# One TensorE visit per attention unit, its values two units late and copied out by ScalarE, in a two-layer hybrid step

## The chip, the cores and the metric

The kernel runs on one core of a Trainium2 chip. TensorE (PE) multiplies, VectorE (DVE) and ScalarE (ACT) work on what it leaves in PSUM, GpSimd (POOL) and SyncE (SP) only issue DMAs here. The metric is the device time of one execution in microseconds; each kernel is timed several times and the median counts. Times of single instructions come from one profiled execution.

## The reference

Two layers run over 128 context tokens and 256 latent tokens, 2048 wide, in float32. Layer 0 has windowed attention (12 query heads, 4 key/value heads of 128) beside a Fourier mix, layer 1 has pooling beside spatial gating.

```python
mod = jax.nn.silu(cond) @ w_ada[l] + b_ada[l]
shift, scale, gate = jnp.split(mod[:, None, :], 3, axis=-1)
h = rmsnorm(x, norm_pre[l]) * (1 + scale) + shift
proj = h @ w_in[l]                                   # 5120 columns
...
o = jnp.concatenate([jax.nn.silu(g_a) * o_a, jax.nn.silu(g_b) * fourier_mix(u_b)], axis=-1)
...
x = x + gate * rmsnorm(o @ w_out[l], norm_post[l])
```

`o_a` is a softmax over keys and a learned sink, then a product with the values. A context tile sees 128 keys, each of the two latent tiles sees 384 (two latent tiles, partly masked, and 128 cached keys).

## The kernel before, in words

The 384 tokens are three tiles of 128. All projections are cut into 28 chunks of 512 output columns, 14 per layer. A chunk has 16 steps, one per 128 rows of the weight; a step is nine 128x512 matmuls (`k_step`, L866 to L868), three per tile: each float32 operand is split into a high and a low part (`h_op`; `w_hi`, `w_lo`), and high x high, high x low and low x high are summed. ScalarE makes `w_hi` of two steps in one copy (L1082) and VectorE subtracts it to get `w_lo` (L1334), both about three steps ahead, at odd steps, behind everything else that stands at that step.

Everything that is no projection is a side product: TensorE does it between two steps, at a place that a timetable written out in `timetable()` gives (chunk, step). A stretch of side products between two steps is called a visit here. Side products write to two PSUM banks in turn, `bank6` and `bank7`: the list of all side products is dealt out to the two banks alternately. Before it writes, a side product waits until the one before it **in its own bank** has been read and freed (`side_free`). Each engine walks through the same timetable in order, so an instruction that waits holds up all that stands behind it on its engine.

Chunks 0 to 2 (values, keys, first queries) are the opening. Chunk 3 and 4 are the other queries, 5 to 7 gate columns of the attention, 8 and 9 belong to the Fourier mix, 10 to 13 are the output projection of layer 0. Attention is done in 36 units (query group, token tile, head), one unit per two steps, from chunk 3, step 4 to chunk 7. A unit has three side products:

- `scores`: query x keys (one matmul for a context tile, two for a latent one). VectorE adds the mask (L1567), takes the row maximum (L1568) and makes the negative maximum (L1570); ScalarE takes the exponential with a row sum (L1184) and by that frees the bank.
- `turn_p`: TensorE transposes the probabilities (one or three 128x128 blocks, L991), ScalarE copies them to SBUF (L1177).
- `pv`: turned probabilities x values (L1001, one or three matmuls); VectorE copies the 128x128 result to `mixed` (L1576).

Into the same stretch the timetable puts: `turn` (rotated queries are transposed, L970), after VectorE has rotated a tile (four tensor operations from L1403, and the same DVE queue holds the maxima); `ada` (16 small matmuls for the scale of layer 1, L921) and `ada_cols` (four transposes of its result, L929); and on VectorE the `dot` entries (L1339), 128x2048 multiply-and-sum of a streamed weight tile with a condition row, two per tile: 32 for the gate of layer 0 and 32 for the shift of layer 1. At the first three steps of chunks 6, 7 and 8 the gate chunk before is emptied: ScalarE applies Silu to each tile (L1207), VectorE multiplies (L1610). Silu and Exp need different tables of ScalarE, so a table load stands at each change between them.

At the start ScalarE issues two small loads of the condition vectors (L1298, L1299), waits for both, applies Silu to both and then takes the squares for the first norm. The second one, `cond_fl`, is later written to DRAM (`cond_save`) and read back for the `dot` entries.

Of the kernel before, what the change touches and what calls it, by code (L numbers as in the profile page):

```python
# [30 lines left out]
P = 128  # L31
D = 2048
TOKS = 3
# [70 lines left out]
DOT_BLOCKS = [(GATE_BLOCK[0], FIRST, 10, 26, 10), (SHIFT_BLOCK, FIRST + 5, 15, 19, 10)]  # L104
DOT_TILES = [(b[0], j) for b in DOT_BLOCKS for j in range(KT)]
NTH_TILE = {x: n for n, x in enumerate(DOT_TILES)}
DOT_SLOTS = 2
LATE_LOADS = KT
KEPT, SPILLED = 0, (1, 2)
# [42 lines left out]
def timetable():  # L152
# [12 lines left out]
    def first(n, *entry):  # L165
        put(*OPENING[n], *entry)
# [17 lines left out]
    first(3, "cond_save")  # L184
# [57 lines left out]
    turns = []  # L242
# [37 lines left out]
    for c_, s_, c, t in turns:  # L280
        put(c_, s_, "turn", c, t)
    for u in range(HEADS * TOKS):
        put(FIRST, begin + 2 * u, "scores", u)
# [21 lines left out]
    for m, c, s, step, per in DOT_BLOCKS:  # L305
        for j in range(KT):
            for n_cond in range(2):
                put(c, s + step * (2 * j + n_cond) // per, "dot", m, j, n_cond)
        put(c, s + step * 2 * KT // per + 1, "mods", m)
# [11 lines left out]

SIDE = {"first_ada", "first_cols", "h", "h_a", "h_b", "ada", "ada_cols", "gate_turn", "turn", "turn_p", "pv", "scores", "o", "dft_ctx", "dft_lat",
# [14 lines left out]
def hybrid_step(nc, x_prompt, x_sample, cond_cols, cond_flat, ada_first, first_cols, ada_tiles, ada_groups, ada_halves,  # L337
# [59 lines left out]
    with ExitStack() as ctx:  # L397
# [123 lines left out]
        sgu_in = sem("sgu_in")  # L521
        cond_saved = sem("cond_saved")
# [202 lines left out]
        def _(pool):  # L725
# [30 lines left out]
            pool.dma_start(first_c[:, :, :], first_cols).then_inc(first_in, 16)  # L756
            pool.dma_start(mod_c[:, :, :], mod_cols).then_inc(mod_in, 16)
# [21 lines left out]
            wait_full(pool, "pv", len(units) - 1)  # L779
# [22 lines left out]
        def _(pe):  # L802
# [78 lines left out]
            def side_product(e):  # L881
# [89 lines left out]
                elif what == "scores":  # L971
                    g, t, i = units[e[1]]
                    h = 4 * g + i
                    kv = h // Q_PER_KV

                    wait_free(pe, "turn", first_q + g, t)
                    for s in range(1 if t == 0 else TOKS):
                        wait_free(pe, "turn", roped_chunks[0], s)
                    q = qk_t[:, h, t * P:(t + 1) * P]
                    if t == 0:  # L980
                        last = pe.matmul(out[:, 0:P], q, qk_t[:, HEADS + kv, 0:P], start=True, stop=True)
                    else:
                        pe.wait_ge(attn_in, 16 * 5)
                        pe.matmul(out[:, 0:2 * P], q, qk_t[:, HEADS + kv, P:NT], start=True, stop=True)  # L984
                        last = pe.matmul(out[:, 2 * P:NT], q, cache_k_sb[:, kv, :], start=True, stop=True)
                elif what == "turn_p":
                    u = e[1]

                    wait_free(pe, "scores", u)
                    for s in range(1 if units[u][1] == 0 else TOKS):  # L990
                        last = pe.transpose(out[:, s * P:(s + 1) * P], probs[:, s * P:(s + 1) * P], ident[:, :])  # L991
                elif what == "pv":
                    u = e[1]
                    g, t, i = units[u]
                    kv = (4 * g + i) // Q_PER_KV
                    wait_free(pe, "turn_p", u)
                    wait_acc(pe, v_chunk, TOKS - 1)
                    vs = slice(kv * HD, (kv + 1) * HD)
                    values = [v_nat[:, 0, vs]] if t == 0 else [v_nat[:, 1, vs], v_nat[:, 2, vs], cache_v_sb[:, vs]]
                    for s, v in enumerate(values):  # L1000
                        last = pe.matmul(out[:, 0:HD], probs_t[:, s * P:(s + 1) * P], v,  # L1001
                                         start=s == 0, stop=s == len(values) - 1)
# [62 lines left out]
        def _(act):  # L1065
# [54 lines left out]

            def part(e):
                what = e[0]
                if what == "cond_save":

                    act.wait_ge(cond_ready, 3)
# [52 lines left out]
                elif what == "scores":  # L1178
                    u = e[1]
                    n = P if units[u][1] == 0 else NT  # L1180
# [3 lines left out]
                    freed(act.activation(probs[:, 0:n], side_bank(e)[:, 0:n], ACT.Exp, bias=neg_max[:, u:u + 1],  # L1184
                                         scale=SCALE, accum_out=row_sum[:, u:u + 1]), e)
# [5 lines left out]
                elif what == "evac":  # L1191
# [18 lines left out]
                    elif kind in ("v", "ub", "uc"):  # L1210
                        wait_chunk(act, c)
                        if kind == "ub" and t == 0:

                            wait_full(act, "pv", len(units) - 1)
                            act.wait_ge(v_stored, 16)
# [83 lines left out]
            act.dma_start(cond_fl[:, :], cond_flat).then_inc(cond_landed, 16)  # L1299
            act.wait_ge(cond_landed, 32)  # L1300
# [4 lines left out]
            act.activation(cond_fl[:, :], cond_fl[:, :], ACT.Silu).then_inc(cond_ready, 1)  # L1305
# [14 lines left out]
        def _(dve):  # L1320
# [88 lines left out]
            def part(e):  # L1409
# [145 lines left out]
                elif what == "scores":  # L1555
# [16 lines left out]
                elif what == "pv":  # L1572
                    g, t, i = units[e[1]]
                    h = 4 * g + i
# [279 lines left out]
```

## Time and profile before

| | us |
|---|---|
| median of 3 runs | 1136.75 (1134.54 to 1136.89) |
| the profiled execution | 1135.78 |
| its span in the trace | 1134.0 |
| PE busy in the span | 1102.7 |
| DVE busy | 697.0 |
| ACT busy | 415.6 |

The span runs from the first to the last traced instruction; the execution is 1.8 us longer. Matmul ends are modelled, so the start-to-start distance of matmuls is the safer number. PEclk is the granted clock of TensorE as a share of its full 2.4 GHz; 0.50 is 1.2 GHz. In the timeline a row gives start, duration, engine, line, operation and tiles, how many instructions it merges, and in brackets how long the engine had been idle and what ended that.

### The profile page before, as it was taken

How to read it: one execution, taken by the hardware profiler on the slowest of the kernel's cores; microseconds unless marked ns; L12 is line 12 of the kernel's file. 1: busy time of each engine (PE TensorE's matmuls, PEld its weight loads, DVE VectorE, ACT ScalarE, POOL GpSimd, SP SyncE). 2: the span in 40 equal slices, each digit the busy share in tenths (PEclk: the TensorE clock that was granted, in tenths of full speed). 3: DMA queues.
4: the chain of work that ended last, by engine and by line, in shares of the span. 5: the costliest groups of instructions: out<-in, count | busy, mean ns of one | idle time of the engine just before them, and what ended most of it. 6: DMA issues, size and time to landing. Idle time of an engine off the chain costs nothing.

```text
span 1134.0 us, 13582 instructions
## 1 busy us (share of the span) xinstructions
PE 1102.7 (97%) x5360; PEld 879.7 (78%) x5360; DVE 697.0 (61%) x1031; ACT 415.6 (37%) x652; POOL 32.7 (3%) x64
## 2 busy tenths in 40 slices
PE   5999999999999999999999899999999999999997
PEld 3566677787877887788888788888888888888885
DVE  3444455878777687689874664566756765343335
ACT  4333333333445343233333872223343323243332
POOL 0000010000000000000020000000000000000000
PEclk8999999999999999999999899999999999999999
DMA  8988875656455467567786133546355655434423
GB/s 358 387 337 327 291 261 236 235 193 224 178 192 232 171 260 314 227 238 255 290 312 242 46 140 124 183 177 221 137 199 186 223 176 195 153 137 157 135 88 112
DMA packets 39440, 242.29 MB, mean 214 GB/s; under 512 B 4912, under 2 KB 5008, under 8 KB 13392
## 3 DMA queue, kind: packets, MB, share of 16 engines
q1 hardware_dynamic: 29232, 190.85, 44.7%
q0 software_dynamic: 7312, 46.28, 11.2%
q10 hardware_dynamic: 2832, 4.28, 1.3%
q8 instruction: 43, 0.70, 0.2%
q14 instruction: 21, 0.17, 0.0%
HBM read 237.67 MB, written 3.72 MB: 213 GB/s over the span
## 4 chain that ended last, share of the span: by engine, by line
PE 91%; DVE 4%; DMA 3%; ACT 2%; issue 1%; DVEq 0%; SPq 0%; ACTq 0%
PE bank L866 26%; PE bank L868 25%; PE bank L867 25%; DMA raw_first<-in_ada_first 2%; PE bank L900 2%; PE bank L1001 2%; PE bank L921 1%; PE bank L1043 1%; PE bank L984 1%; PE bank L945 1%; PE bank L960 1%; DVE w_lo L1334 1%; PE bank L991 1%; DMA cond_fl<-in_cond_flat 1%; DVE x L1374 1%; PE bank L820 1%
## 5 line engine op out<-in xcount | busy, mean ns | idle before, releaser
L866 PE MATMUL bank<-w_hi,h_op 128*128 128x512 f32 x1116 | 456.0, 409 | 2.6 <-DVE h_op L1537 2.5
L868 PE MATMUL bank<-w_hi,h_op 128*128 128x512 f32 x1116 | 437.9, 392 | 0.0
L867 PE MATMUL bank<-w_lo,h_op 128*128 128x512 f32 x1116 | 436.9, 391 | 0.0
L1334 DVE TENSOR_TENSOR w_lo<-raw,w_hi 128x1024 fp32r<-128x1024 f32 x224 | 273.9, 1224 | 193.1 <-ACT w_hi L1082 192.9
L1082 ACT ACTIVATE w_hi<-raw 128x1024 fp32r<-128x1024 f32 x224 | 235.1, 1054 | 262.4 <-PE bank L868 248.0
L866 PEld LDWEIGHTS bank<-w_hi,h_op 128*128 128x128 f32 x1116 | 210.8, 189 | 63.2 <-issue 22.7
L868 PEld LDWEIGHTS bank<-w_hi,h_op 128*128 128x128 f32 x1116 | 210.2, 188 | 45.8
L867 PEld LDWEIGHTS bank<-w_lo,h_op 128*128 128x128 f32 x1116 | 210.9, 189 | 38.9
L866 PE MATMUL bank<-w_hi,o_low 128*128 128x512 f32 x192 | 75.8, 395 | 0.3 <-DVE w_lo L1334 0.3
L868 PE MATMUL bank<-w_hi,o_low 128*128 128x512 f32 x192 | 74.9, 390 | 0.0
L867 PE MATMUL bank<-w_lo,o_low 128*128 128x512 f32 x192 | 74.8, 389 | 0.0
L1339 DVE SCALAR_TENSOR_TENSOR dot_raw<-dot_raw,cond_sb 128x2048 f32<-128x2048 f32 x32 | 73.1, 2284 | 0.0
L1138 ACT ACTIVATE silu<-bank,shift_t,scale_t 128x128 f32<-128x128 f32 (+1 forms) x58 | 26.4, 505 | 69.3 <-PE bank L945 69.3
L866 PEld LDWEIGHTS bank<-w_hi,o_low 128*128 128x128 f32 x192 | 36.1, 188 | 7.6 <-DVE w_lo L1334 0.5
L868 PEld LDWEIGHTS bank<-w_hi,o_low 128*128 128x128 f32 x192 | 36.0, 188 | 7.6
L867 PEld LDWEIGHTS bank<-w_lo,o_low 128*128 128x128 f32 x192 | 36.1, 188 | 7.1
L1177 ACT ACTIVATE probs_t<-bank 128x384 f32<-128x384 f32 (+1 forms) x36 | 15.1, 419 | 71.5 <-PE bank L991 71.5
L1339 DVE SCALAR_TENSOR_TENSOR late_junk<-raw,cond_half 128x1024 bf16<-128x1024 f32 x32 | 39.0, 1220 | 1.4 <-DMA cond_half<-cond_rows 1.4
L1339 DVE SCALAR_TENSOR_TENSOR raw<-raw,cond_half 128x1024 f32<-128x1024 f32 x32 | 39.0, 1219 | 0.0
L1537 DVE TENSOR_TENSOR h_op<-silu,h_op 128x384 fp32r<-128x384 f32 x29 | 16.2, 558 | 35.8 <-ACT h_op L1142 35.6
L1184 ACT ACTIVATE probs<-bank,neg_max 128x384 f32<-128x384 f32 (+1 forms) x36 | 18.4, 510 | 51.3 <-DVE neg_max L1570 51.2
L1339 DVE SCALAR_TENSOR_TENSOR mixed<-dot_raw,cond_sb 128x2048 bf16<-128x2048 f32 x16 | 36.5, 2279 | 0.4 <-DMA cond_sb<-cond_rows 0.4
(198 smaller groups left out, 869.0 us busy)
## 6 DMA issues: line engine op xcount, KB each, us to landing
raw<-in_w_in SPq DMA_DIRECT2D x68, 1024.0 KB, 5.0
dot_raw<-in_ada_tiles POOLq DMA_DIRECT2D x32, 1024.0 KB, 5.1
raw<-in_w_out SPq DMA_DIRECT2D x32, 1024.0 KB, 5.1
raw_first<-in_ada_first SPq DMA_DIRECT2D x25, 1024.0 KB, 9.2
raw<-in_ada_groups SPq DMA_DIRECT2D x16, 1024.0 KB, 6.6
raw<-in_ada_halves SPq DMA_DIRECT2D x16, 1024.0 KB, 4.8
raw<-in_w_in SPq DMA_DIRECT2D x24, 512.0 KB, 7.3
dot_raw<-in_ada_first SPq DMA_DIRECT2D x7, 1024.0 KB, 7.1
```

The lines of the kernel that those rows point to most:

```text
L866: pe.matmul(out, operand(layer, kind, 0, k, t), hi, start=k == begin, stop=False)
L867: pe.matmul(out, operand(layer, kind, 0, k, t), lo, start=False, stop=False)
L868: last = pe.matmul(out, operand(layer, kind, 1, k, t), hi, start=False, stop=k == end)
L900: last = pe.matmul(out[32 * j:32 * j + 32, 0:n_], cond[:, ks * part + k_, :], slot[:, n_ * k_:n_ * (k_ + 1)], start=part == 0 and k_ < 4, ...
L1001: last = pe.matmul(out[:, 0:HD], probs_t[:, s * P:(s + 1) * P], v, start=s == 0, stop=s == len(values) - 1)
L1082: act.activation(w_hi[:, half % WRING, :, :].rearrange("p k n -> p (k n)"), src, ACT.Copy)\
L1138: last = act.activation(full[:, lo_:hi_], side_bank(e)[:, lo_:hi_], ACT.Identity, bias=shift_t[:, k, c_:c_ + 1], scale=scale_t[:, k, c_:c_ ...
L1177: freed(act.activation(probs_t[:, 0:n], side_bank(e)[:, 0:n], ACT.Copy), e)
L1184: freed(act.activation(probs[:, 0:n], side_bank(e)[:, 0:n], ACT.Exp, bias=neg_max[:, u:u + 1], scale=SCALE, accum_out=row_sum[:, u:u + 1]), e)
L1334: dve.tensor_tensor(w_lo[:, half % WRING, :, :].rearrange("p k n -> p (k n)"), src, hi, ALU.subtract)\
L1339: return dve.scalar_tensor_tensor(out=product, in0=tile, scalar=1.0, in1=cond_row, op0=ALU.mult, op1=ALU.mult, accum_out=total)
L1537: dve.tensor_tensor(h_op[:, 1, k, :], h_full[k % 2], h_op[:, 0, k, :].bitcast(F32), ALU.subtract)\
```

## The change

The timetable has one entry `attend` n per two steps, and 38 of them. In one side product, into one bank, it computes the values of unit n-2 (into columns 384 to 511) and then the scores of unit n (into columns 0 to 383). The transposes of unit n-1 follow it in the same visit. The `pv` entries at odd steps are gone. ScalarE's `exp` of unit n is an entry of its own behind the copy of the turned probabilities; behind the exponential ScalarE also copies the values of unit n-2 out (`keep_values`), and only that frees the bank. VectorE's copy of the values is gone. The 64 `dot` entries stand at other steps: the gate's at even steps behind the maximum, and none at steps 0 to 3 of chunks 6, 7 and 8. `cond_fl` is loaded by GpSimd's queue instead of ScalarE's, its Silu stands in the opening, and the load of `mod_c` waits until the first operand is ready.

```diff
-DOT_BLOCKS = [(GATE_BLOCK[0], FIRST, 10, 26, 10), (SHIFT_BLOCK, FIRST + 5, 15, 19, 10)]
+GATE_AT = [(FIRST, s) for s in (10, 12, 14)]
...
+SHIFT_AT = [(FIRST + 6, 3 + 17 * n // 10) for n in range(2 * KT)]
...
+VALUES_LAG = 2
...
-    first(3, "cond_save")
+    first(3, "cond_silu")
+    first(5, "cond_save")
...
-    for u in range(HEADS * TOKS):
-        put(FIRST, begin + 2 * u + 2, "turn_p", u)
-        put(FIRST, begin + 2 * u + 3, "pv", u)
...
-    for u in range(HEADS * TOKS):
-        put(FIRST, begin + 2 * u, "scores", u)
+    for n in range(HEADS * TOKS + VALUES_LAG):
+        put(FIRST, begin + 2 * n, "attend", n)
+        if 0 < n <= HEADS * TOKS:
+            put(FIRST, begin + 2 * n, "turn_p", n - 1)
+        if n < HEADS * TOKS:
+            put(FIRST, begin + 2 * n, "exp", n)
...
+            pool.dma_start(cond_fl[:, :], cond_flat).then_inc(cond_fl_in, 16)
+            wait_h(pool, 0, 0)
             pool.dma_start(mod_c[:, :, :], mod_cols).then_inc(mod_in, 16)
...
+                elif what == "attend":
+                    if e[1] >= VALUES_LAG:
+                        u = e[1] - VALUES_LAG
+                        g, t, i = units[u]
+                        kv = (4 * g + i) // Q_PER_KV
+                        wait_free(pe, "turn_p", u)
+                        wait_acc(pe, v_chunk, TOKS - 1)
+                        vs = slice(kv * HD, (kv + 1) * HD)
+                        values = [v_nat[:, 0, vs]] if t == 0 else [v_nat[:, 1, vs], v_nat[:, 2, vs], cache_v_sb[:, vs]]
+                        for s, v in enumerate(values):
+                            last = pe.matmul(out[:, NT:NT + HD], probs_t[:, s * P:(s + 1) * P], v,
+                                             start=s == 0, stop=s == len(values) - 1)
+                    if e[1] < len(units):
...
+            def keep_values(e):
+
+                g, t, i = units[e[1] - VALUES_LAG]
+                h = 4 * g + i
+                return act.activation(mixed[:, t, h * HD:(h + 1) * HD], side_bank(e)[:, NT:NT + HD], ACT.Copy)
...
-                    freed(act.activation(probs[:, 0:n], side_bank(e)[:, 0:n], ACT.Exp, bias=neg_max[:, u:u + 1],
-                                         scale=SCALE, accum_out=row_sum[:, u:u + 1]), e)
+                    last = act.activation(probs[:, 0:n], side_bank(scores)[:, 0:n], ACT.Exp, bias=neg_max[:, u:u + 1],
+                                          scale=SCALE, accum_out=row_sum[:, u:u + 1])
+                    if u >= VALUES_LAG:
+                        last = keep_values(scores)
+                    freed(last, scores)
...
-            act.dma_start(cond_fl[:, :], cond_flat).then_inc(cond_landed, 16)
-            act.wait_ge(cond_landed, 32)
+            act.wait_ge(cond_landed, 16)
...
-                elif what == "pv":
-                    g, t, i = units[e[1]]
-                    h = 4 * g + i
-                    wait_full(dve, *e)
-                    freed(dve.tensor_copy(mixed[:, t, h * HD:(h + 1) * HD], side_bank(e)[:, 0:HD]), e)
```

Place one is the visit behind step 6 of chunk 4, on TensorE: the third rotated tile of chunk 3 and `ada_cols` 0 fall together there. L866 to L868 are a step's matmuls, L991 the transposes of probabilities, L984 and L985 scores, L929 `ada_cols`. Before:

```order
L868 MATMUL bank5<-w_hi_61,h_op_54 128x512
L991 MATMUL bank7<-ident_63,probs_98 128x128 x3
L984 MATMUL bank6<-qk_t_55 128x256
L985 MATMUL bank6<-cache_k_sb_94,qk_t_55 128x128
L929 MATMUL bank7<-ident_63,ada_row_77 128x128 x4
L866 MATMUL bank3<-w_hi_61,h_op_54 128x512
```

Now, with L988 the values, L1004 and L1005 the scores, L1011 the transposes of probabilities and L936 `ada_cols`:

```order
L875 MATMUL bank5<-w_hi_61,h_op_54 128x512
L988 MATMUL bank7<-v_nat_93,probs_t_99 128x128 x2
L988 MATMUL bank7<-cache_v_sb_95,probs_t_99 128x128
L1004 MATMUL bank7<-qk_t_55 128x256
L1005 MATMUL bank7<-cache_k_sb_94,qk_t_55 128x128
L1011 MATMUL bank6<-ident_63,probs_98 128x128 x3
L936 MATMUL bank7<-ident_63,ada_row_77 128x128 x4
L873 MATMUL bank3<-w_hi_61,h_op_54 128x512
```

Before, `ada_cols` stood in the bank of the transposes; now it stands in the bank of the scores of the same visit. The values that followed one step later (in the bank of the scores, then) have moved in front of the scores.

Place two is steps 0 to 2 of chunk 6, where gate chunk 5 is emptied and `ada_cols` 1 stands, which has moved to the bank of the scores in the same way. On ScalarE, before (L1207 Silu of a tile and its table, L1177 copy of turned probabilities, L1184 exponential and its table, L1082 `w_hi`):

```order
L1207 ACT_TABLE_LOAD
L1207 ACTIVATE silu_79<-bank0 128x512
L1177 ACTIVATE probs_t_99<-bank7 128x384
L1184 ACT_TABLE_LOAD
L1184 ACTIVATE probs_98,row_sum_84<-bank6,neg_max_83 128x384
L1207 ACT_TABLE_LOAD
L1207 ACTIVATE silu_79<-bank1 128x512
L1082 ACTIVATE w_hi_61<-raw_60 128x1024
L1207 ACTIVATE silu_79<-bank2 128x512
L1177 ACTIVATE probs_t_99<-bank6 128x384
L1184 ACT_TABLE_LOAD
L1184 ACTIVATE probs_98,row_sum_84<-bank7,neg_max_83 128x384
```

Now (L1233 Silu, L1195 copy of turned probabilities, L1207 exponential, L1134 copy of the values, L1091 `w_hi`):

```order
L1233 ACT_TABLE_LOAD
L1233 ACTIVATE silu_79<-bank0 128x512
L1195 ACTIVATE probs_t_99<-bank7 128x384
L1207 ACT_TABLE_LOAD
L1207 ACTIVATE probs_98,row_sum_84<-bank6,neg_max_83 128x384
L1134 ACTIVATE mixed_53<-bank6 128x128
L1233 ACT_TABLE_LOAD
L1233 ACTIVATE silu_79<-bank1 128x512
L1091 ACTIVATE w_hi_61<-raw_60 128x1024
L1233 ACTIVATE silu_79<-bank2 128x512
L1195 ACTIVATE probs_t_99<-bank7 128x384
L1207 ACT_TABLE_LOAD
```

The order of tables is the same; a copy of the values stands behind each exponential.

On VectorE at the same place, before (L1610 the gate's multiplies, L1567 mask, L1568 maximum, L1570 its negative, L1576 copy of values, L1339 a `dot`, L1334 `w_lo`):

```order
L1610 SCALAR_TENSOR_TENSOR mixed_53<-mixed_53,inv_sum_86,silu_79 128x128 x4
L1567 TENSOR_TENSOR bank6<-bank6,mask_sb_97 128x128
L1568 TENSOR_REDUCE row_max_82<-bank6 128x1
L1570 TENSOR_SCALAR neg_max_83<-row_max_82,neg_sinks_81 128x1
L1610 SCALAR_TENSOR_TENSOR mixed_53<-mixed_53,inv_sum_86,silu_79 128x128 x4
L1576 COPY mixed_53<-bank7 128x128
L1339 SCALAR_TENSOR_TENSOR dot_raw2_76,mods_67<-dot_raw2_76,cond_sb_50 128x2048
L1334 TENSOR_TENSOR w_lo_62<-raw_60,w_hi_61 128x1024
L1610 SCALAR_TENSOR_TENSOR mixed_53<-mixed_53,inv_sum_86,silu_79 128x128 x4
L1567 TENSOR_TENSOR bank7<-bank7,mask_sb_97 128x128
```

Now:

```order
L1631 SCALAR_TENSOR_TENSOR mixed_53<-mixed_53,inv_sum_86,silu_79 128x128 x4
L1593 TENSOR_TENSOR bank6<-bank6,mask_sb_97 128x128
L1594 TENSOR_REDUCE row_max_82<-bank6 128x1
L1596 TENSOR_SCALAR neg_max_83<-row_max_82,neg_sinks_81 128x1
L1631 SCALAR_TENSOR_TENSOR mixed_53<-mixed_53,inv_sum_86,silu_79 128x128 x4
L1358 TENSOR_TENSOR w_lo_62<-raw_60,w_hi_61 128x1024
L1631 SCALAR_TENSOR_TENSOR mixed_53<-mixed_53,inv_sum_86,silu_79 128x128 x4
L1593 TENSOR_TENSOR bank6<-bank6,mask_sb_97 128x128
```

The copy of the values and the `dot` are gone from between the two maxima.

## Rows read from the trace of the kernel before

**Rows 1.** The page, busy time of each engine in the span.
```profile
PE 1102.7 (97%) x5360; PEld 879.7 (78%) x5360; DVE 697.0 (61%) x1031; ACT 415.6 (37%) x652; POOL 32.7 (3%) x64
```
**Rows 2.** Waits of PE, 165 to 405 us: total us, times, longest us.
```profile
PE bank L1001 <- ACT probs L1184: 3.0, 2, 2.7
```
**Rows 3.** Groups by line and shape, 160 to 520 us: busy us, mean ns.
```profile
L1177 ACT ACTIVATE probs_t<-bank 128x128 f32<-128x128 f32 x12 | 3.3, 277 | 26.6 <-PE bank L991 26.6
...
L1339 DVE SCALAR_TENSOR_TENSOR dot_raw<-dot_raw,cond_sb 128x2048 f32<-128x2048 f32 x24 | 54.7, 2281 | 0.0
...
L1576 DVE COPY mixed<-bank 128x128 f32<-128x128 f32 x36 | 10.4, 289 | 25.3 <-PE bank L1001 25.3
```
**Rows 4.** Timeline of two undisturbed latent units, 299 to 308 us.
```profile
299.38 0.60 PE L984 MATMUL bank<-qk_t 128*128 128x256 f32 x2
...
304.86 0.49 PE L991 MATMUL bank<-ident,probs 128*128 128x128 f32 x3
...
305.18 0.60 PE L984 MATMUL bank<-qk_t 128*128 128x256 f32 x2
305.38 0.49 ACT L1177 ACTIVATE probs_t<-bank 128x384 f32<-128x384 f32 x1 [1.86 <-PE bank L991]
...
307.21 0.59 ACT L1184 ACTIVATE probs<-bank,neg_max 128x384 f32<-128x384 f32 x1 [1.34 <-DVE neg_max L1570]
```
**Rows 5.** Timeline at place one, 229 to 239 us.
```profile
230.86 0.60 PE L970 MATMUL bank<-ident,roped 128*128 128x128 f32 x4
...
231.89 0.48 PE L866 MATMUL bank<-w_hi,h_op 128*128 128x512 f32 x1
...
234.03 0.49 PE L991 MATMUL bank<-ident,probs 128*128 128x128 f32 x3
...
237.38 0.58 ACT L1184 ACTIVATE probs<-bank,neg_max 128x384 f32<-128x384 f32 x1 [2.33 <-DVE neg_max L1570]
...
238.10 0.71 PE L1001 MATMUL bank<-v_nat,probs_t 128*128 128x128 f32 x4 [0.28 <-ACT probs L1184]
...
238.79 0.48 PE L866 MATMUL bank<-w_hi,h_op 128*128 128x512 f32 x1
```
**Rows 6.** Timeline at place two, 306 to 332 us.
```profile
308.67 1.92 PE L921 MATMUL bank<-raw,cond 128*32 128x512 f32 x16
310.53 0.50 PE L866 MATMUL bank<-w_hi,h_op 128*128 128x512 f32 x1
...
313.23 0.49 ACT L1177 ACTIVATE probs_t<-bank 128x384 f32<-128x384 f32 x1 [2.49 <-PE bank L991]
...
315.06 0.58 ACT L1184 ACTIVATE probs<-bank,neg_max 128x384 f32<-128x384 f32 x1
...
315.75 1.28 ACT L1207 ACT_TABLE_LOAD   x1
...
323.32 0.30 DVE L1567 TENSOR_TENSOR bank<-bank,mask_sb 128x128 f32<-128x128 f32 x1
...
324.49 0.58 ACT L1184 ACTIVATE probs<-bank,neg_max 128x384 f32<-128x384 f32 x1 [3.68 <-DVE neg_max L1570]
...
325.22 0.71 PE L1001 MATMUL bank<-v_nat,probs_t 128*128 128x128 f32 x4 [2.74 <-ACT probs L1184]
```
**Rows 7.** Windows: width, busy time of each engine, then PEclk, DMA share, GB/s.
```profile
322.20:325.20 3.00, 0.28 (x2) 0.00 (x0) 2.29 (x9) 0.71 (x3) 0.00 (x0) 1.00 0.74 254
627.00:630.60 3.60, 0.84 (x7) 0.87 (x8) 3.56 (x8) 3.38 (x8) 0.00 (x0) 1.00 0.00 0
630.60:637.40 6.80, 6.37 (x21) 4.97 (x19) 1.75 (x6) 3.02 (x9) 0.00 (x0) 0.50 0.00 1
```
**Rows 8.** Timeline of the start: ScalarE, PE, VectorE.
```profile
9.24 0.35 ACT L1304 ACTIVATE cond<-cond_in 128x32 f32<-128x32 f32 x2 [6.23 <-DMA cond_fl<-in_cond_flat]
...
16.54 1.93 PE L900 MATMUL bank<-raw_first,cond 128*32 128x256 f32 x16 [1.33 <-DMA raw_first<-in_ada_first]
...
18.94 0.42 DVE L1436 COPY rows<-bank 128x256 f32<-128x256 f32 x1
```

More of the change, by code:

```diff
@@ L304, in timetable @@
         put(FIRST, 5 + 14 * (2 * g + 1) + 3, "ada_cols", g)
[L305 to L309, printed above, removed]
+    for m, dots_at in DOT_BLOCKS:
+        assert len(dots_at) == 2 * KT
+        for n, (c, s) in enumerate(dots_at):
+            put(c, s, "dot", m, n // 2, n % 2)
+        put(c, s + 1, "mods", m)
     for i in range(LATE_LOADS):
@@ L318, in timetable @@
     return at
-SIDE = {"first_ada", "first_cols", "h", "h_a", "h_b", "ada", "ada_cols", "gate_turn", "turn", "turn_p", "pv", "scores", "o", "dft_ctx", "dft_lat",
+SIDE = {"first_ada", "first_cols", "h", "h_a", "h_b", "ada", "ada_cols", "gate_turn", "turn", "turn_p", "attend", "o", "dft_ctx", "dft_lat",
         "dft_ch", "pool", "pool_mix", "mix"}
@@ L970, in side_product @@
                         last = pe.transpose(out[:, h * P:(h + 1) * P], src[:, h * P:(h + 1) * P], ident[:, :])
[L971 to L985 removed]
+                elif what == "attend":
[11 more added lines that the diff above has]
+                    if e[1] < len(units):
+                        u = e[1]
+                        g, t, i = units[u]
+                        h = 4 * g + i
+                        kv = h // Q_PER_KV
+                        wait_free(pe, "turn", first_q + g, t)
+                        for s in range(1 if t == 0 else TOKS):
+                            wait_free(pe, "turn", roped_chunks[0], s)
+                        q = qk_t[:, h, t * P:(t + 1) * P]
+                        if t == 0:
+                            last = pe.matmul(out[:, 0:P], q, qk_t[:, HEADS + kv, 0:P], start=True, stop=True)
+                        else:
+                            pe.wait_ge(attn_in, 16 * 5)
+                            pe.matmul(out[:, 0:2 * P], q, qk_t[:, HEADS + kv, P:NT], start=True, stop=True)
+                            last = pe.matmul(out[:, 2 * P:NT], q, cache_k_sb[:, kv, :], start=True, stop=True)
@@ L986, in side_product @@
                 elif what == "turn_p":
                     u = e[1]
-                    wait_free(pe, "scores", u)
+                    wait_free(pe, "attend", u)
                     for s in range(1 if units[u][1] == 0 else TOKS):
                         last = pe.transpose(out[:, s * P:(s + 1) * P], probs[:, s * P:(s + 1) * P], ident[:, :])
-                elif what == "pv":
[L993 to L1002, printed above, removed]
@@ L1554, in part @@
                                             ALU.subtract), e)
-                elif what == "scores":
+                elif what == "attend":
+                    if e[1] >= len(units):
+                        return
                     u = e[1]
```

35 lines of the change are left out of this document (21 added, 14 removed).

## The prediction

> **What bounds the kernel now.** I read the page first: PE is busy 97% of the span and no other engine more than 61% [rows 1]. So a microsecond counts only if TensorE waits less or does less. The list of PE's waits in the attention stretch shows one group of any size, the values product L1001 held by ScalarE's exponential, 3.0 us, of which one wait is 2.7 [rows 2]. The timeline then shows what a unit needs between its scores and the moment its bank is free, and the two places where that is late. The 2.7 us lie at place two [rows 6], most of the rest at place one [rows 5]. The sum below goes by step starts, which count a wait in full.
>
> **The chain of a unit.** Let S be the start of a latent unit's scores. In an undisturbed unit the exponential starts at S + 2.03 (305.18 to 307.21) [rows 4]. From its start until ScalarE does something new, with its row sum read out, pass 0.69 us (315.06 to 315.75) [rows 6]. So far the bank is free at about S + 2.7; the change adds a 128x128 copy out of PSUM, 0.28 us by the copy of the same shape on the same engine [rows 3]: S + 3.0. The operations that leave VectorE, 36 copies of 0.29 us, together 10.4 us [rows 3], lie on an engine that is idle 39% of the time [rows 1]; on TensorE's path they are worth nothing by themselves.
>
> On TensorE the pieces are: transposes of a latent unit 0.32 (304.86 to 305.18) [rows 4]; scores ahead of another product about 0.65, an estimate from the merged row's 0.60 for the first two and a third product behind; values about 0.66 (0.69 with the step behind it, 238.10 to 238.79) [rows 5]; a step behind a visit 2.14 (231.89 to 234.03) [rows 5], one without about 2.05.
>
> An attention product at the next even step arrives at S + 0.65 + 0.32 + 2.14 + 2.05 = S + 5.2, well after S + 3.0. A `turn` or `ada` at the odd step, which now always stands in the bank of the scores, arrives at S + 3.1: just in time, if VectorE and ScalarE were on time. A third product in the same visit arrives at S + 1.0 and has to wait for the whole chain. The new order shows two of these, `ada_cols` 0 and 1; `ada_cols` 2 comes behind the last scores and finds its bank free.
>
> **Place one (chunk 4, step 6).** Let T be the start of the second turn, 230.86 [rows 5]. ScalarE copies it, makes `w_hi`, VectorE makes `w_lo`, rotates the third tile and only then takes the maximum; the exponential starts at T + 6.52 (237.38) [rows 5]. The change touches nothing in this string. So the bank is free at T + 6.52 + 0.69 + 0.28 = T + 7.5. TensorE gets to `ada_cols` at T + 0.44 (four transposes) + 2.14 + 0.66 + 0.65 + 0.32 = T + 4.2: a wait of 3.3 us. With `ada_cols` 0.4 and a step 2.1 the following step starts at T + 10.0. Before, that step started at 238.79 = T + 7.93, its wait included [rows 5]. That is 2.1 later, and one set of values, 0.66, is still to come: **+2.7** (bounds +1.8, if the string is a us earlier than in the rows, and +3.3).
>
> **Place two (chunk 6, steps 0 to 2).** Let A be the end of chunk 5's last step; before, its values and then `ada` (308.67) followed, so A = 307.92. Now `ada` starts at A, the steps resume at A + 1.86 (308.67 to 310.53) [rows 6], the visit starts at A + 4.0, its transposes at A + 5.3. ScalarE's copy starts 0.52 later (304.86 to 305.38) [rows 4], at A + 5.9; the exponential 1.83 behind that, table load included (313.23 to 315.06) [rows 6], A + 7.7; Silu's table 0.69 + 0.28 later, A + 8.7. From that load to the next mask passed 7.57 us (315.75 to 323.32) [rows 6]; a `dot` of 2.28, of which 2.2 count start to start, and a copy of about 0.2 fall out [rows 3]: 5.2, so the mask is at A + 13.9. The exponential follows 1.17 later (323.32 to 324.49) [rows 6], the bank is free at A + 16.0. TensorE gets there after two visits and steps 49 and 50 counted from chunk 3: A + 5.3 + 0.25 + 2.14 + 2.05 = A + 9.8, + 0.66 + 0.65 + 0.32 = A + 11.4. A wait of 4.6 us, where 2.7 was. With 0.4 and 2.1 the next step starts at A + 18.5; before it was 325.22 + 0.69 = A + 18.0 [rows 6]. One set of values is owed: +0.5 + 0.66 = **+1.1** (bounds -0.5 and +2).
>
> **The small ones.** Eleven `turn` or `ada` products within attention arrive with 0.1 us to spare; the waits there now and the ones before (Rows 2's remainder and others too short for the list) I set equal: **0** (bounds -1.0, all old ones gone, and +3.3, 0.3 at each). One visit less per unit spares TensorE a return to the steps; no row shows that price alone. It is bounded by 0 and by a sixth of a matmul's start-to-start (2.14 / 9 = 0.24), 0.04 x 36 = 1.5; I take **-0.9**. The `dot` entries are the same in number and length; in chunks 10 to 12 they come slightly denser, beside the output projection's VectorE work: **0** (bounds -0.5 and +0.6).
>
> **The start.** ScalarE waits for `cond_fl` until 9.24 [rows 8]. Without it the norm ends earlier, but the first condition product waits for a weight DMA at 16.54 and runs until 18.47; only VectorE's copy behind it, at 18.94 because the norm still runs, can move [rows 8]: **-0.4** (bounds 0 and -1.6, if the next weights also come earlier). The Silu of `cond_fl` and one table load move into the opening, where ScalarE idles several us between its operations; cost 0, at worst 1.5.
>
> **The clock.** The wait of place two before, PE busy 0.28 of 3.00 us, kept the granted clock at 1.00; a stretch of 3.60 us with 0.84 busy between the layers was followed by 6.80 us at 0.50, that is 1.2 instead of 2.4 GHz [rows 7]. The new waits, 3.3 and 4.6 us of nothing at all, lie between and beyond these. A fall that is as long as that one costs at most half of 6.8 = 3.4 us, less by what TensorE still waits in it or if it recovers sooner: 1.5 to 3.4, I take 2.3. At 0.85 for the longer wait and 0.45 for the shorter that is 1.3 falls: **+2.9** (bounds 0 and +6.8).
>
> The Trainium skill (TensorE: Matmul & The Clock Gate, HAM oscillation) tells of matmul bursts parted by waits, where each long enough wait sends the array back to half rate and the warm-up is paid again. By that rule the two waits are worse than their length; the rows at the layer change agree (1.00, then 0.50), the 3.00 us wait does not contradict it.
>
> The skill's page ScalarE: Activation LUTs (What ACT_TABLE_LOAD costs) counts about 2.66 us for a switch of table sets, load and drain. By that, place two with its two switches on the path would come some 2.8 us later than above. The trace has 1.28 for the load and the next operation 0.01 to 0.04 us behind it; the measurement decides.
>
> **Sum.** On the profiled execution, 1135.8 (0.9 under the median of the runs, inside their spread): 2.7 + 1.1 - 0.9 - 0.4 = +2.5 without the clock, + 2.9 = +5.4. I predict 1141.
>
> **Rivals.**
> 1. *The waits come, the clock stays.* For it: it stayed in the 3.00 us wait [rows 7]. Against: 4.6 is longer than anything it withstood here. 1135.8 + 2.5 = 1138.3, or 1137 with the small waits at their good end.
> 2. *Faster: the new order relieves VectorE enough.* The old waits of about 3.3 us at the two places, 0.9 for visits, 0.4 at the start and 1 of small waits go, and no new ones come: 1135.8 - 5.6 = 1130. It decides at place one: if the bank is free before T + 4.2 instead of T + 7.5. For it: copies and `dot` entries leave the queue ahead of the maxima. Against: the string at place one is `w_hi`, `w_lo` and rotation, none of which moves.
> 3. *Worse: both waits drop the clock for the full stretch, and odd-step products wait too.* 1135.8 + 2.5 + 6.8 + 1 = 1146. Against: some of a low stretch falls into the wait itself.
>
> **How the numbers follow.** A measurement of this kernel tells about 0.2%, 2.3 us, from no change. Forecast 0.60 (its own range 1138.5 to 1144.5), rival 1 0.22, rival 2 0.12, rival 3 0.06. Slower than 1139.0: nearly all of forecast and rival 3 and a little of rival 1, 0.65; rival 1 mostly within, with the forecast's lower edge, 0.22; faster 0.13. The range leaves out rival 2's core and rival 3's: 1134.5 to 1145.
>
> **What the profile after would show.** Right: PE idle some 3 us ahead of L936 at chunk 4 and some 4.5 at chunk 6, ended by ScalarE's copy L1134; the old waits of the values gone; PEclk at 0.50 in a slice behind one of them. The first step of the opening starts 0.4 earlier than before. Wrong: no wait ahead of L936, or a clock of 1.00 throughout attention, or waits of 0.5 and more at the `turn` and `ada` products of odd steps.

## The result and the profile after

The changed kernel takes 1142.72 us (median of 4, 1141.45 to 1143.84) against 1136.13 for the kernel before; the ratio is 1.0053, with a 95% interval of 1.0038 to 1.0069. It is slower, by about what was forecast (1141). The sum behind the forecast was only partly right, though: a loss of nearly 5 us was missing from it, and other terms that came out lower made up for it.

The profiled execution of the changed kernel took 1141.45 us, its span is 1139.6. The list of PE's waits over the whole span (total us, times, longest us):

```profile
PE bank L936 <- ACT mixed L1134: 7.2, 2, 4.2
PE bank L886 <- DMA ident<-in_identity: 7.0, 1, 7.0
PE bank L907 <- DMA raw_first<-in_ada_first: 3.8, 4, 2.5
PE bank L960 <- DVE diag L1726: 3.4, 2, 2.9
PE bank L1016 <- DMA dft_sb<-in_dft: 2.9, 1, 2.9
```

The waits for `ident`, `raw_first` and `diag` are in the kernel before as well. Two entries are new. L936 is `ada_cols`, held by ScalarE's copy of the values, at two places; it replaces the values' own wait of [rows 2]. L1016 is the first Fourier product, held by the DMA of its matrices. No term of the prediction speaks of that one.

Place one in the timeline (start, duration, engine, line, operation; the bracket is idle time and what ended it), which answers to [rows 5]:

```profile
229.23 0.60 PE L977 MATMUL bank<-ident,roped 128*128 128x128 f32 x4
...
233.08 0.49 PE L1011 MATMUL bank<-ident,probs 128*128 128x128 f32 x3
...
235.75 0.58 ACT L1207 ACTIVATE probs<-bank,neg_max 128x384 f32<-128x384 f32 x1 [1.65 <-DVE neg_max L1596]
...
236.32 0.27 ACT L1134 ACTIVATE mixed<-bank 128x128 f32<-128x128 f32 x1
...
236.64 0.66 PE L936 MATMUL bank<-ident,ada_row 128*128 128x128 f32 x4 [3.06 <-ACT mixed L1134]
```

With T = 229.23 the exponential starts at T + 6.52, the bank is free at T + 7.4, and TensorE is there behind its transposes at T + 4.2. Place two, which answers to [rows 6]:

```profile
308.56 1.92 PE L928 MATMUL bank<-raw,cond 128*32 128x512 f32 x16
...
314.97 1.28 ACT L1207 ACT_TABLE_LOAD   x1
...
316.27 0.58 ACT L1207 ACTIVATE probs<-bank,neg_max 128x384 f32<-128x384 f32 x1
...
319.70 0.49 PE L1011 MATMUL bank<-ident,probs 128*128 128x128 f32 x3
...
323.46 0.58 ACT L1207 ACTIVATE probs<-bank,neg_max 128x384 f32<-128x384 f32 x1 [1.33 <-DVE neg_max L1596]
...
324.35 1.12 PE L936 MATMUL bank<-ident,ada_row 128*128 128x128 f32 x4 [4.16 <-ACT mixed L1134]
```

The four transposes of `ada_cols` last 1.12 here and 0.66 at place one: the clock. The windows of the same kernel show it (width, busy time of PE, PEld, DVE, ACT, POOL, then PEclk, DMA share, GB/s), as in [rows 7]:

```profile
236.00:237.00 1.00, 0.36 (x3) 0.37 (x4) 0.00 (x0) 1.00 (x4) 0.00 (x0) 1.00 0.04 16
237.00:238.00 1.00, 1.00 (x7) 0.88 (x6) 0.63 (x2) 0.53 (x1) 0.00 (x0) 1.00 0.00 0
...
324.00:325.00 1.00, 0.65 (x3) 0.65 (x4) 0.00 (x0) 1.00 (x4) 0.00 (x0) 0.50 0.00 0
...
326.00:327.00 1.00, 1.00 (x4) 0.71 (x4) 0.83 (x1) 0.00 (x0) 0.00 (x0) 0.50 0.00 0
...
454.00:456.00 2.00, 0.02 (x1) 0.00 (x0) 0.00 (x0) 0.00 (x0) 0.00 (x0) 1.00 0.94 386
...
457.00:458.00 1.00, 1.00 (x3) 0.82 (x4) 0.00 (x0) 0.00 (x0) 0.00 (x0) 0.50 0.00 0
```

Behind the wait of place one the clock stays at 2.4 GHz; at the end of those of place two and of the Fourier product it falls to 1.2.

Where the time went is read from step starts, the start of the first matmul of a step (chunk.step), in the two profiled executions:

| step | before | after | after - before | stretch | change |
|---|---|---|---|---|---|
| 3.4 | 178.99 | 177.72 | -1.27 | the opening | -1.27 |
| 4.6 | 231.89 | 229.59 | -2.30 | attention up to place one | -1.03 |
| 4.8 | 238.79 | 239.20 | +0.41 | place one | +2.71 |
| 6.2 | 316.35 | 316.34 | -0.01 | between the places | -0.42 |
| 6.4 | 325.91 | 328.26 | +2.35 | place two | +2.36 |
| 8.0 | 405.84 | 408.00 | +2.16 | rest of attention | -0.19 |
| 9.3 | 449.66 | 451.82 | +2.16 | chunk 8 | 0 |
| 9.5 | 454.87 | 461.74 | +6.87 | first Fourier product | +4.71 |
| 14.0 | 632.23 | 638.88 | +6.65 | chunks 9 to 13 | -0.22 |
| 14.2 | 640.36 | 646.04 | +5.68 | change of layers | -0.97 |
| near the end of 27 | 1123.93 | 1129.66 | +5.73 | layer 1 | +0.05 |

The largest single entry is the Fourier product. GpSimd's timeline of the changed kernel, and of the kernel before, tells why:

```profile
437.75 0.53 POOL L741 DMA_DIRECT2D dot_raw<-in_ada_tiles  x1 [8.62 <-DVE dot_raw L1363]
444.45 0.53 POOL L741 DMA_DIRECT2D dot_raw<-in_ada_tiles  x1 [6.17 <-DVE dot_raw L1363]
444.96 0.53 POOL L787 DMA_DIRECT2D dft_sb<-in_dft  x1
```
```profile
435.59 0.53 POOL L736 DMA_DIRECT2D dot_raw<-in_ada_tiles  x1 [11.04 <-DVE dot_raw L1339]
436.11 0.53 POOL L780 DMA_DIRECT2D dft_sb<-in_dft  x1
```

The load of the Fourier matrices (`dft_sb`) stands in GpSimd's queue behind the load of a `dot` tile, and that one waits until VectorE has done with the last gate tile, whose buffer it takes. The new steps put the last gate entry at chunk 8 step 14, where the old ones had it at step 10. So the Fourier load is issued 8.9 us later. It also takes 11.8 us to land instead of 8.3. When it is issued now, three loads of 1 MB of SyncE's queue are still under way (issued at 438.6, 439.0 and 439.5, landed at 445.4, 447.9 and 452.2); before, the next loads of that queue were issued behind it, from 436.5 on. Before, it landed at 444.4, 7 us early; now TensorE is ready for it at 454.0 and waits until 456.87. The later issue alone would not have cost a wait here: with 8.3 us the load would have landed at 453.3.

### The profile page after: what moved, and what is told of

It is laid out like the page before. It is cut to its first block, busy times and chain, and to the rows that moved or that the text cites. A ratio compares the mean times of both kernels' runs of the same rounds, so it can differ in the third digit from the quotient of the medians.

```text
span 1139.6 us, 13559 instructions
## 1 busy us (share of the span) xinstructions
PE 1102.9 (97%) x5360; PEld 880.8 (77%) x5360; DVE 689.2 (60%) x995; ACT 422.9 (37%) x689; POOL 33.3 (3%) x65
## 4 chain that ended last, share of the span: by engine, by line
PE 89%; DVE 4%; DMA 4%; ACT 2%; issue 1%; SPq 0%; DVEq 0%; POOL 0%; ACTq 0%
PE bank L873 25%; PE bank L875 25%; PE bank L874 25%; DMA raw_first<-in_ada_first 3%; PE bank L907 2%; PE bank L988 1%; PE bank L928 1%; DMA dft_sb<-in_dft 1%; DVE w_lo L1358 1%; PE bank L1052 1%; PE bank L967 1%; PE bank L1004 1%; PE bank L952 1%; PE bank L1011 1%; DVE x L1398 1%
## 5 line engine op out<-in xcount | busy, mean ns | idle before, releaser
L1091 ACT ACTIVATE w_hi<-raw 128x1024 fp32r<-128x1024 f32 x224 | 235.3, 1056 | 262.2 <-PE bank L875 244.3
L1195 ACT ACTIVATE probs_t<-bank 128x384 f32<-128x384 f32 (+1 forms) x36 | 15.1, 420 | 93.6 <-PE bank L1011 93.5
L1363 DVE SCALAR_TENSOR_TENSOR shift_junk<-dot_raw,cond_sb 128x2048 bf16<-128x2048 f32 x16 | 36.7, 2294 | 0.0
```

The costliest lines, as they stand in the source:

```text
L1091: act.activation(w_hi[:, half % WRING, :, :].rearrange("p k n -> p (k n)"), src, ACT.Copy)\
L1195: freed(act.activation(probs_t[:, 0:n], side_bank(e)[:, 0:n], ACT.Copy), e)
L1363: return dve.scalar_tensor_tensor(out=product, in0=tile, scalar=1.0, in1=cond_row, op0=ALU.mult, op1=ALU.mult, accum_out=total)
```

## Experiments

All times are medians; ratios are to the kernel before, run beside each (its median was 1136.9 in all three groups).

**The Fourier load ahead.**

```diff
-            load_tiles(DOT_SLOTS, KT + DOT_SLOTS)
+            load_tiles(DOT_SLOTS, KT - 1)
             wait_full(pool, "attend", len(units) + VALUES_LAG - 1)
             pool.dma_start(dft_sb[:, :], dft).then_inc(dft_in, 16)
-            load_tiles(KT + DOT_SLOTS, 2 * KT)
+            load_tiles(KT - 1, 2 * KT)
```

> The changed kernel, with one thing moved on GpSimd's queue: the load of the Fourier matrices stands ahead of the load of the last gate tile, right behind the last attention unit, instead of behind two more tile loads. Theory (the Fourier load is late because it stands behind a tile load that waits for the last gate dot entries, which moved from chunk 8 step 10 to step 14): issued at about 409 us instead of 445.0, landed long before 454, no wait ahead of chunk 9 step 4, and its 4.7 us (2.9 idle, the rest half clock) come back: 1142.7 - 4.7 = 1138.0. Rival (the DMA rings are full there and the time is only passed on, to a weight load or to the layer change, where the changed kernel was 1.3 better than before): 1139.3 to 1142.7.

Measured 1139.63, ratio 1.0018 (1.0006 to 1.0030). GpSimd in this kernel:

```profile
410.96 0.53 POOL L741 DMA_DIRECT2D dot_raw<-in_ada_tiles  x1 [11.56 <-DVE dot_raw L1363]
411.48 0.53 POOL L787 DMA_DIRECT2D dft_sb<-in_dft  x1
```

The load is issued 33 us earlier, lands in 8.2, and nothing waits for it; steps 9.3 to 9.5 take as long as before the change. By the ratios 0.0035, 4.0 us, come back. In medians it is 3.1, which lies in the rival's range; the profile shows no weight load that took the time over. Its change of layers did take 8.2 us, where the changed kernel's took 7.2, with 6.8 us at half clock there instead of 3.4; that does not hang on the load, as with the load ahead and `ada_cols` moved (below) it took 6.7. The profile also shows the clock at half behind both waits of attention, that is behind the one of place one too, where the profile of the changed kernel had 1.00:

```profile
235.00:237.00 2.00, 1.31 (x5) 1.25 (x6) 0.16 (x2) 1.58 (x4) 0.00 (x0) 0.56 0.00 0
237.00:238.00 1.00, 1.00 (x4) 0.78 (x3) 1.00 (x2) 0.00 (x0) 0.00 (x0) 0.50 0.00 0
...
328.00:330.00 2.00, 2.00 (x7) 1.52 (x6) 0.00 (x0) 0.00 (x0) 0.00 (x0) 0.50 0.74 221
```

**The new `dot` steps alone**, in the kernel before (`GATE_AT`, `SHIFT_AT` and their loop, as in the diff of the change).

> The kernel before, with nothing but the new steps of the dot entries. Theory (the new steps alone make the Fourier load late): the load issued near 442, landed near 454, where TensorE wants it at 451.7: a wait of 2 to 3 us and 1.5 of half clock, against some 2.4 won at chunk 6, where two dot entries leave the queue ahead of the maximum: 1136.1 + 4 - 2.4 = 1137.7. Rival (the lateness belongs to the new attend visits or to the weight stream): no Fourier wait, 1133.7 to 1136.

Measured 1138.76, ratio 1.0013 (1.0003 to 1.0023). PE's waits:

```profile
PE bank L1011 <- DMA dft_sb<-in_dft: 4.2, 1, 4.2
...
PE bank L1005 <- ACT probs L1188: 0.8, 2, 0.5
```

Both halves of the theory show: the Fourier wait comes without any merged visit, and the values' wait at place two shrinks from 2.7 to at most 0.5, as a `dot` of 2.28 leaves VectorE's queue there (steps 6.2 to 6.4 are 2.2 shorter). The expectation counted two; the trace of the kernel before has one ahead of that maximum and the other behind it. The Fourier load takes 13.1 us to land here, again with three of SyncE's loads under way. The table by itself loses more than it wins, unless the load is moved.

**`ada_cols` away from the attend visit.**

```diff
-        put(FIRST, 5 + 14 * (2 * g + 1) + 3, "ada_cols", g)
+        put(FIRST, 5 + 14 * (2 * g + 1) + (8 if g < 2 else 3), "ada_cols", g)
```

> The changed kernel, with ada_cols 0 and 1 five steps later, at odd steps where nothing else stands (chunk 4 step 11, chunk 6 step 7), instead of third in an attend visit. Theory (the two waits of 3.1 and 4.2 us come only from the bank that ada_cols shares with the attend of its own visit): both go, with the half clock behind the second one (1.4 us), at most 0.3 of new waits; the Fourier wait stays, since its cause is tied to steps: 1142.7 - 8.6 = 1134.1. Rival 1 (the exponentials there are late for everyone; the next transposes or values wait instead): 1138 to 1142. Rival 2 (the Fourier load is late in time and not in steps, so it takes back what TensorE wins): 1138 and more, with a Fourier wait of 7 us and more.

Measured 1134.3, ratio 0.9970 (0.9958 to 0.9981), as the theory has it. The first rival falls: no other product waits in attention. So does the second: the Fourier wait is 2.7, where it was 2.9, since the load, too, is issued earlier (438.5).

```profile
PE bank L1016 <- DMA dft_sb<-in_dft: 2.7, 1, 2.7
```

**Both edits.**

> The changed kernel with both edits, the Fourier load ahead and ada_cols 0 and 1 later. Theory (independent causes, they add): 1142.7 - 4.7 - 8.6 = 1129.4, or 1130.7 if the layer change takes its 1.3 back. Rival (the two hide one another or the waits come back elsewhere): above 1133.

Measured 1128.23, ratio 0.9917 (0.9903 to 0.9931): they add, and this beats the kernel before by some 9 us. A second measurement of it, for the comparisons below:

> The fastest kernel so far once more (one visit, ada_cols 0 and 1 later, Fourier load ahead), for a comparison on one chip with the two below: 1128.2 as before, by every theory.

Measured 1128.71, ratio 0.9928 (0.9915 to 0.9940).

**The clock.** The waits of place one and two, this time with TensorE at work in them.

```diff
+                if what == "ada_cols" and e[1] < 2:
+                    wait_acc(pe, (3, 5)[e[1]], 0)
+                    for _ in range((23, 33)[e[1]]):
+                        pe.matmul(acc((3, 5)[e[1]], 0)[:, 0:P], ident[:, :], ident[:, :], start=True, stop=True)
```

> The changed kernel with the Fourier load ahead (1139.6), in which TensorE now multiplies identities into a free accumulator bank, 23 times and 33 times, some 2.5 and 3.6 us, in the two waits ahead of ada_cols 0 and 1; the results are not used. The waits keep their length by the trace of the kernel without this (3.06 and 4.16). Theory (behind an idle wait the granted clock falls to half in some executions, for 3 to 7 us, which costs 1.4 to 2.9 each time; behind a filled one it doesn't): no slice under 1.00 behind either place, and 2 to 3 us faster than the 1139.6, so 1137. Rival (the clock doesn't hang on these waits, or the short matmuls don't keep it): half clock as before, 1139.6.

Measured 1140.3, ratio 1.0032 (1.0020 to 1.0044): not faster. The clock did stay at 1.00 at both places, but the expectation had the products at half their length. Each is two instructions of 0.11 us, and they overran the waits:

```profile
234.33 5.30 PE L895 MATMUL bank<-ident 128*128 128x128 f32 x46
...
322.88 7.53 PE L895 MATMUL bank<-ident 128*128 128x128 f32 x66
```

With 12 and 17 products:

> The changed kernel with the Fourier load ahead (1139.6), with TensorE's two waits ahead of ada_cols filled again, this time with 12 and 17 identity products, which by the trace of the fuller version take 0.23 us each, 2.8 and 3.9 us, and so end inside the waits of 3.06 and 4.16. Theory (the half clock behind the idle waits costs the 2.8 us that the prediction's clock term and the two earlier profiles give on average): 1136.8, all slices behind both places at 1.00. By the fuller version, 1140.3 less the 1.9 and 3.1 us by which its products overran: 1135.3. Rival (the fall costs nothing that isn't lost elsewhere): 1139.6.

Measured 1134.92, ratio 0.9983 (0.9974 to 0.9992). The chain is what it was, the products end inside the waits (0.7 us of waiting is left in all), and the clock stays:

```profile
PE bank L940 <- ACT mixed L1138: 0.7, 2, 0.4
```
```profile
234.00:237.00 3.00, 2.62 (x21) 2.31 (x20) 1.30 (x4) 1.78 (x4) 0.00 (x0) 1.00 0.02 5
...
322.00:325.00 3.00, 2.63 (x19) 2.27 (x18) 1.31 (x4) 1.78 (x4) 0.00 (x0) 1.00 0.00 0
325.00:328.00 3.00, 3.00 (x15) 2.49 (x14) 0.60 (x1) 0.00 (x0) 0.00 (x0) 1.00 0.44 112
```

Against the same kernel with idle waits, 1.0018, this is 0.0035 or 4.0 us (4.7 in medians). So much the half clock of the two places costs; the two intervals together allow 2.3 to 5.7, and the theory's 2.8 lies within. It is not a matter of single profiles: the mean granted clock of an execution is 0.987 to 0.992 with idle waits and 0.991 to 0.996 with filled ones. In this kernel, without any fall, steps 4.6 to 4.8 lose 2.71 to the kernel before and steps 6.2 to 6.4 lose 1.00: the price of the waits alone.

The same at the change of layers, in the fastest kernel:

```diff
-    pre(L1, "warm", L1 + 1, 10)
+    pre(L1, "warm", L1 + 1, 22)
```

> The fastest kernel so far, with 22 instead of 10 identity products at the change between the layers, where TensorE stands idle for 2.91 us behind them (12 more fill 2.8 us). Theory (the half clock that follows there comes from this idle time): no slice under 1.00 behind it, and 1.4 to 3 us faster, 1125.2 to 1126.8. Rival (the clock falls there for another reason, or the extra products delay the first real one): 1128.2 or slower.

Measured 1127.41, ratio 0.9912 (0.9896 to 0.9927). In its profile no window behind the change of layers is under 1.00; in that of the kernel with 10 products the window behind the wait is at 0.50 (first fence: 22 products, second: 10):

```profile
624.00:626.00 2.00, 1.23 (x9) 0.88 (x8) 1.52 (x4) 1.90 (x7) 0.00 (x0) 1.00 0.00 0
626.00:628.00 2.00, 1.88 (x8) 1.52 (x9) 0.72 (x2) 1.07 (x3) 0.00 (x0) 1.00 0.00 0
```
```profile
624.00:626.00 2.00, 1.88 (x8) 1.35 (x7) 1.12 (x4) 1.94 (x6) 0.00 (x0) 0.50 0.00 0
626.00:628.00 2.00, 2.00 (x7) 1.58 (x7) 0.72 (x2) 0.70 (x3) 0.00 (x0) 0.71 0.00 0
```

The clock went as the theory says, and the mean clock of its executions is 0.994 to 0.997, where it was 0.991 to 0.994. The 1.3 us against 1128.71 lie just under its range, and the two intervals overlap, so the gain itself stays unproven. It is the fastest median of all.

**What the merged visit is worth.** The kernel before with the new `dot` steps, the new start and the Fourier load ahead, which leaves two differences to the fastest kernel: the merge (with ScalarE's copy of the values), and `ada_cols` 0 and 1, which stand here where they stood before:

> The kernel before with the new dot steps, the new start and the Fourier load ahead, that is the fastest kernel so far (one visit, ada_cols later, Fourier load ahead) without the merged visit and without ScalarE's copy of the values. Theory (one visit less per unit is worth 0.03 us on each of 36 units, by two undisturbed steps of 5.80 before and 5.77 after, and some 1.4 of short waits before the odd-step products go): 1128.2 + 1.1 + 1.4 = 1130.7. Rival (the merge is worth nothing by itself, the gain is that of the dot entries and the start): 1128 to 1129. Rival 2 (it is worth more, because VectorE is rid of 36 copies ahead of the maxima): 1132 and more.

Measured 1130.11, ratio 0.9943 (0.9932 to 0.9955), near the theory's 1130.7. Against the two measurements of the fastest kernel that is 1.9 and 1.4 us by medians (for the second the intervals overlap). Steps 3.4 to 9.3 take 267.58 here and 265.39 to 265.49 in four profiles with the merge, 2.1 less. All that PE waits for in that stretch here is the values:

```profile
PE bank L1010 <- ACT probs L1196: 0.8, 2, 0.5
```

`ada_cols` itself waits for nothing, so the difference is put down to the merge; with `ada_cols` at equal steps it was not measured.

**Who copies the values.** VectorE, ahead of the mask, in the fastest kernel:

```diff
+                        last = dve.tensor_copy(mixed[:, t, h * HD:(h + 1) * HD], side_bank(e)[:, NT:NT + HD])
```

> The fastest kernel so far, with VectorE instead of ScalarE copying the values out, in the same place of the chain: ahead of the mask instead of behind the exponential. Theory (the chain from the scores to the free bank only trades a copy of 0.28 on ScalarE for one of 0.29 on VectorE, and no product needs the bank within 0.3 us of when it comes free): the same, 1128.2, within 1. Rival (the 36 copies of 0.29 ahead of the maxima make VectorE late where it also rotates and weighs, and odd-step products wait 0.3 each at eleven places): 1130 and more.

Measured 1128.25, ratio 0.9921 (0.9909 to 0.9934), against 1128.71: the same. The longest new wait in attention is 0.2.

**The old `dot` steps** in the changed kernel (the two tables taken back).

> The changed kernel with the old steps of the dot entries. Theory (the new steps cost the late Fourier load and win at chunk 6): the Fourier load is issued at about 440 and no one waits for it, 4.7 less; the wait ahead of ada_cols 1 is longer by one dot entry of 2.28: 1142.7 - 4.7 + 2.3 = 1140.3. Rival (the old steps also delay the maxima of other units, whose bank the merged visit needs sooner): waits of 0.5 and more at several attend or turn products, 1142 and more.

Measured 1142.87, ratio 1.0053 (1.0037 to 1.0068), executions from 1140.18 to 1146.45. PE's waits:

```profile
PE bank L932 <- ACT mixed L1130: 9.5, 2, 6.4
...
PE bank L973 <- ACT mixed L1130: 0.4, 1, 0.4
```

The wait at place two is 6.4, as the theory has it (4.2 + 2.3), and there is no Fourier wait; the profiled execution took 1140.18. The median is the rival's, but hardly by its mechanism: one wait of 0.4 is all that the list has of it. The profiled execution is the fastest, with an opening 2.2 us shorter than that of the changed kernel's profile; with that opening it would be 1142.3. Behind the opening it loses 1.5 at place one, where its clock falls, 0.9 between the places and 2.3 at place two, and it wins the 4.7 at the Fourier product. In the changed kernel, then, the new steps won about what they cost: 1142.72 with them, 1142.87 without. Executions of this kernel with a lower mean clock take longer (0.990 at 1140.18, 0.985 at 1146.45); where those lose it is not shown.

**The new start alone**, in the kernel before.

> The kernel before, with nothing but the new start: the condition vector of the dot entries is loaded by GpSimd's queue, its Silu stands in the opening, mod_c is loaded later. Theory (the first condition product waits for its weight DMA either way, and only VectorE's copy behind it moves): 0.4 faster. Rival (the changed kernel's profile was 1.3 ahead at the end of the opening, and that is the edit): 1.3 faster. Rival 2 (the opening varies by as much from one execution to the next): no difference that five rounds show.

Measured 1135.96, ratio 0.9989 (0.9979 to 1.0000). Some 1.2 us, with 0 and 2.4 as bounds: this does not tell the theory's 0.4 from the rival's 1.3. In the profiles the opening with the new start ends between 3.4 us earlier and 0.9 later than that of the kernel before, so one pair of profiles says little about it. Much of this spread goes with the clock: in the opening TensorE stood at 0.50 for 3.4 us in the profile that is 3.4 early, for 13.7 in the one that is 0.9 late, and for 10.2 in that of the kernel before. Three profiles with the new start and 10.2 us of half clock end the opening 0.7 to 1.1 earlier than that one, which is more than the forecast; a single profile of the old start doesn't prove it. This run shows something else: its wait at place two is the 2.7 of [rows 2], and the clock fell behind it, where the kernel before had 1.00:

```profile
322.00:325.00 3.00, 0.39 (x2) 0.00 (x0) 2.38 (x9) 0.62 (x3) 0.00 (x0) 1.00 0.73 240
...
327.00:329.00 2.00, 2.00 (x6) 1.55 (x5) 2.00 (x3) 0.00 (x0) 0.00 (x0) 0.50 0.00 0
```

## Why the prediction came out right, and where it was wrong

| term | forecast | profile after | what settled it |
|---|---|---|---|
| place one, without the clock | +2.7 | +2.71 | no fall there; +2.71 with the wait filled |
| place two, without the clock | +1.1 | +1.0 of 2.36 | +1.00 with the wait filled |
| clock behind the two | +2.9 | +1.4 | 4.0 by ratios (2.3 to 5.7) |
| visits and short waits | -0.9 | -1.64 | merge -1.4 to -2.1; new steps alone -0.97 |
| start | -0.4 | -1.27 | 0 to -2.4, open |
| `dot` entries, Fourier product | 0 | +4.71 | Fourier load ahead, new steps alone |
| change of layers | none | -0.97 | the clock there differs between executions |
| chunks 9 to 13 and layer 1 | none | -0.17 | new steps alone -0.24 up to chunk 13 |
| sum | +5.4 | +5.7 | |

**The two places: right, mechanism and size.** A third product in a visit that shares the bank of the visit's own attend has to wait for the whole chain of that unit. Forecast for place one were the exponential at T + 6.52, the free bank at T + 7.5, TensorE at T + 4.2 and the next step at T + 10.0; measured were T + 6.52, T + 7.4, T + 4.2 and T + 10.0. For place two, with A = 308.55, the bank was forecast free at A + 16.0 and TensorE there at A + 11.4; it was A + 15.8 and A + 11.5. Moving `ada_cols` takes both waits away, and nothing else comes late. The 2.66 us for a table switch that the Trainium skill gives (ScalarE: Activation LUTs, What ACT_TABLE_LOAD costs) would, by an estimate from that figure, have put place two later by about 2.8; the profile has 1.28 for the load, and the exponential 0.02 behind it.

**The `dot` entries: wrong.** The step that failed reads "in chunks 10 to 12 they come slightly denser, beside the output projection's VectorE work: 0 (bounds -0.5 and +0.6)". It priced them as work on VectorE alone, and as such they did cost nothing in chunks 10 to 12. But a `dot` entry also gives back a buffer, GpSimd waits for that buffer before it issues the next tile, and the Fourier load stood behind that issue. The gate's last entry moved by four steps and the Fourier load moved with it, 6.7 us nearer to its product. That used up nearly all of the 7 us that it had to spare; the 3.5 us that it took longer to land, behind SyncE's three loads, made the rest: 2.9 of idle time and a half clock behind it. The trace of before had the rows for this: the issue at 436.11, right behind a tile load that VectorE released.

**The clock: right in kind, its size not told from the forecast.** The forecast of 1.3 falls at 2.3 us each was 2.9. The profiled execution had one of the two and paid 1.4, the 2.36 of place two less its 1.00; over many executions it is 4.0, and the 2.9 lies within the bounds. Rival 1, waits with the clock at 1.00, is what place one did in this one execution. By the rule of the Trainium skill (TensorE: Matmul & The Clock Gate, HAM oscillation) a long enough wait between bursts sends the array back to half rate. Place two (0.50 behind 4.16 us of waiting) and the filled waits (1.00) agree with it; the wait of 3.06 was followed by 1.00 in one kernel's profile and by 0.50 in another's.

**Visits, short waits and start: right in sign, too small, and not all for the reason given.** The visits' -0.9 was -1.64 with the short waits. The merge alone came out at 1.4 to 2.1 over the whole of attention, but in the stretches of this term the new `dot` steps alone, in the kernel before, already give -0.97 (-0.10, -0.40 and -0.47), where the forecast had nothing for them. The eleven products at odd steps indeed arrive just in time: no wait for them reaches the list of the changed kernel. The forecast for the start lies within the measured bounds, 0 to 2.4.

That the time was met is partly luck: the missing 4.7 was mostly offset by a start 0.9 better, visits 0.7 better, a clock 1.5 better in this execution, and 1.0 at the change of layers, which the edit has no part in. Rival 2's state, no new wait and the old ones gone, forecast at 1130, is what the kernel reaches once `ada_cols` and the Fourier load are moved, at 1128.2.

## What to carry to other kernels

When entries of a timetable are moved, follow each of them to what it releases: a buffer that comes free later holds the next load in its queue, and with it all loads behind that one, also those for a quite different stage; a load that is issued later can also meet other traffic and land more slowly. Before a product is put third into a visit that alternates between two banks, look whether its bank is the one that the same visit has just filled. Here an idle TensorE cost more than its idle time, and filling a wait that stayed was worth 4 us, as long as the filling ended inside the wait.

## What the runs showed of the hardware

- Waits of equal length did not always have the same effect on the clock: 3.06 us idle at place one was followed by 1.00 in one profile and by 0.50 in another, and the 2.7 us of place two before likewise. The stretch at 0.50 at place two lasted 3.4 us in the changed kernel's profile and 6.8 us in that of the kernel with the Fourier load ahead.
- Identity products whose results nobody reads kept the clock at 1.00 in the profiles of all three kernels where they filled a wait. At the two places that was worth 4.0 us by ratios (2.3 to 5.7), with the waits unchanged.
- The same load of 578 KB landed 8.1 to 9.4 us behind its issue in eleven profiles in which at most one of SyncE's 1 MB loads was under way when it was issued, and 11.6 to 13.1 us behind it in the three (the changed kernel, `ada_cols` moved, the new `dot` steps alone) in which three were.
